# Expert retrieval that gathers v token by token, one tile behind u, and sums by narrow matmuls

### What is the reference?

```python
s = jnp.einsum('chpq,hpnq->chpn', q, sub_keys)
s_top, i_top = lax.top_k(s, P_TOPK)
cand = s_top[:, :, 0, :, None] + s_top[:, :, 1, None, :]
best, j = lax.top_k(cand.reshape(cand.shape[0], P_HEADS, P_TOPK * P_TOPK), P_TOPK)
e = (jnp.take_along_axis(i_top[:, :, 0], j // P_TOPK, axis=-1) * P_KEYS
     + jnp.take_along_axis(i_top[:, :, 1], j % P_TOPK, axis=-1))
gate = jax.nn.softmax(best.astype(jnp.float32), axis=-1)
u = jnp.take(u_tab, e, axis=0)
hid = jax.nn.gelu(jnp.einsum('cd,chkd->chk', xc, u), approximate=False)
vsel = jnp.take(v_tab, e, axis=0)
return jnp.einsum('chk,chkd->cd', gate * hid, vsel)
```

### What does the change do?

- u of a tile is gathered and multiplied as before. v of that tile is gathered during u of the next tile, so the stage starts with 128 slots of u alone and ends with 128 gathers of v alone.
- A gather of v now brings the 128 experts of one token, one slot to a partition. For this the tile's row numbers, kept as floats in `w.places`, are turned by one PE transpose, and DVE copies them into `by_token`.
- The weights of a tile, tokens on partitions, are turned by one PE transpose once all are there. ACT writes them into `wide`: for each token a block of 32 columns, in which only the token's own column is not zero. Four tokens in turn belong to the four quarters of the output's partitions.
- For each token PE multiplies its block of 32 columns by the gathered rows in two matmuls of 512 columns (line 1788 of the changed kernel), into 32 partitions of PSUM. The diagonals and `diag` are gone.
- The sums of a tile are copied, turned and added to x while the next tiles are under way: three PSUM regions take turns, and DVE adds at i = 24 of the tile after.
- All loops are written out, without registers for slot numbers; `stage_rows` and the copies `hs`, `g16`, `gt` are gone.

The core of the diff:

```diff
-    def gather(eng, g, i, free, table, buf, landed):
-        off = bass.IndirectOffsetOnAxis(ap=stage.bitcast(U32)[:, i % GROUP:i % GROUP + 1], axis=0)
-        eng.wait_ge(free, g * GROUP + (i + 1))
...
+    def gather_u(eng, n):
+        if n % GROUP == 0:
+            eng.wait_ge(selected, n // GROUP + 1)
+        if n >= RING:
+            eng.wait_ge(u_free, n - RING + 1)
+        off = bass.IndirectOffsetOnAxis(ap=w.idx.bitcast(U32)[:, n:n + 1], axis=0)
+        eng.indirect_dma_start(ub[:, n % RING, :], None, ut, off).then_inc(u_in[n % RING], 16)
+    def token(n):
+        return 32 * (n % 4) + n % SLOTS // 4
+    def gather_v(eng, n):
...
+        if n >= RING:
+            eng.wait_ge(v_free, n - RING + 1)
+        off = bass.IndirectOffsetOnAxis(ap=by_token[t % 2].bitcast(U32)[:, token(n):token(n) + 1], axis=0)
...
+            for n in range(LEAD):
+                gather_u(eng, n)
+            for n in range(NT + P):
+                if n + LEAD < NT:
+                    gather_u(eng, n + LEAD)
+                if n >= P:
+                    gather_v(eng, n - P)
...
+                if t > 0:
+                    eng.wait_ge(v_free, t * P)
+                if t < TILES:
+                    eng.wait_ge(w_turned, t + 1)
+                    eng.wait_ge(zeroed, 1)
+                    eng.activation(wide[:, :, 0:32 * 32:33], m.bank(6)[:, 0:P].rearrange("p (j i) -> p j i", i=32),
+                                   ACT.Copy).then_inc(spread, 1)
...
-                        for j in range(2):
-                            mm = eng.matmul(m.bank(j), dg[:, r, :], vb[:, r, 512 * j:512 * j + 512], start=False, stop=False)
...
+                        j, k = n % 4, i // 4
+                        for c0 in (0, 512):
+                            mm = eng.matmul(m.ps[(t - 1) % 2][32 * j:32 * j + 32, c0:c0 + 512],
+                                            wide[:, j, 32 * k:32 * k + 32], vb[:, r, c0:c0 + 512],
+                                            start=(k == 0), stop=(k == 31))
```

More of the change, by code:

```diff
@@ L1455, in select_tables, with select_part @@
     w.best, w.place, w.part = m.take(PAIR, TOPK), m.take(PAIR, TOPK).bitcast(U32), m.take(PAIR, TOPK).bitcast(U32)
-    w.e, w.ex, w.rows, w.tot = m.take(PAIR, PAIR * TOPK), m.take(PAIR, TOPK), m.take(GROUP), m.take(PAIR)
+    w.e, w.ex, w.tot = m.take(PAIR, PAIR * TOPK), m.take(PAIR, TOPK), m.take(PAIR)
+    w.places = m.take(2 * SLOTS)
     return w
-def select_part(ch, w, g, part, shifted, exped, softmaxed):
+def select_part(ch, w, g, part, shifted, exped, softmaxed, lap=0):
     eng = ch.eng
@@ L1752, in _ @@
-                eng.tensor_tensor(xs, xs, sums, ALU.add).then_inc(dve, 1)
-                eng.wait_ge(dve, t * 2 + 2)
-                eng.sem_inc(x_out, 1)
+                                weights(eng, t, q - 1)
+                            if q % 2 == 0 and t + 1 < TILES:
+                                g = (t + 1) * GROUPS_T + q // 8
+                                select_part(ch, w, g, q % 8 // 2, shifted, exped, t * GROUPS_T + q // 8 + 1,
+                                            (t + 1) // 2 * 2 * SLOTS)
+                                if q % 8 == 6:
+                                    eng.sem_inc(selected, 1)
@@ new lines, in _ @@
+                    if i == 8 and t < TILES:
+                        eng.wait_ge(places_turned, t + 1)
+                        eng.tensor_copy(by_token[t % 2].bitcast(U32), m.bank(7)[:, 0:P]).then_inc(tokens_ready, 1)
+                    if i == 24 and t >= 2:
+                        eng.wait_ge(turned, t - 1)
+                        turned_sums = m.ps[2][:, :].rearrange("p (k c) -> p k c", c=P)
+                        sums = sm.rearrange("p (k c) -> p k c", c=P)
+                        gt = m.gate2[:, t - 2, :].unsqueeze(2).to_broadcast([P, KB, P])
+                        eng.tensor_tensor(sums, turned_sums, gt, ALU.mult).then_inc(dve, 1)
+                        eng.wait_ge(dve, 2 * (t - 2) + 1)
+                        xs = m.x[:, :, P * (t - 2):P * (t - 2) + P]
+                        eng.tensor_tensor(xs, xs, sums, ALU.add).then_inc(dve, 1)
+                        eng.wait_ge(dve, 2 * (t - 2) + 2)
+                        eng.sem_inc(x_out, 1)
@@ L1756, in _ @@
+                if t < TILES:
+                    weights(eng, t, QT - 1)
         @block.scalar
         def _(eng):
-            with eng.Fori(0, TILES) as t:
-                with eng.Fori(0, GROUPS_T) as tg:
-                    g = t * GROUPS_T + tg
-                    for q in range(QS):
+            for t in range(TILES + 1):
+                for q in range(QT):
+                    if t < TILES:
                         a = slice(SUB * q, SUB * q + SUB)
-                        eng.wait_ge(hid_done, g * QS + (q + 1))
+                        eng.wait_ge(hid_done, t * QT + q + 1)
```

184 lines of the change are left out of this document (74 added, 110 removed).

### What did one profiled run look like?

How to read it: one execution, slowest core, us unless ns; L and a number is a source line. 1 busy time by engine, 2 the same in 40 slices (tenths; PEclk the granted TensorE clock), 3 DMA queues, 4 the chain that set the end, 5 groups by cost and what they waited for, 6 DMA issues and landing times. The chain is left out here.

```text
span 9253.9 us, 95340 instructions
## 1 busy us (share of the span) xinstructions
PE 7315.0 (79%) x31078; PEld 4507.4 (49%) x31078; DVE 4618.2 (50%) x10131; ACT 1801.1 (19%) x3910; POOL 3234.3 (35%) x3073
## 2 busy tenths in 40 slices
PE   6888888889867676776678888889898677666766
PEld 2777776745433222222237777777454322222322
DVE  1555544550375555555525554555304755555555
ACT  1232222210111111111112222221101111111111
POOL 0001001100027777777601100101000377777775
PEclk8999998999988888888889999999998888888888
DMA  3000000112139999999830000001111499999997
GB/s 136 16 9 9 9 9 10 30 35 60 42 107 372 349 366 352 350 363 347 317 131 9 9 9 9 13 14 30 39 52 49 171 367 349 347 357 346 368 336 283
DMA packets 627068, 1521.21 MB, mean 164 GB/s; under 512 B 56546, under 2 KB 285560, under 8 KB 626808
## 3 DMA queue, kind: packets, MB, share of 16 engines
q0 software_dynamic: 368640, 1342.34, 39.0%
q1 hardware_dynamic: 257600, 174.74, 6.2%
q10 hardware_dynamic: 568, 0.22, 0.0%
HBM read 1513.43 MB, written 3.67 MB: 164 GB/s over the span
## 5 line engine op out<-in xcount | busy, mean ns | idle before, releaser
L1793 PE MATMUL ps<-arena 128*128 128x512 f32 x5120 | 2622.3, 671 | 1118.9 <-ACT arena L1686 1116.8
L1793 PEld LDWEIGHTS ps<-arena 128*128 128x128 f32 x5120 | 1075.0, 215 | 2667.7 <-ACT arena L1686 1356.4
L1732 DVE CUSTOM_DVE_ANT_0 arena<-arena 128x1024 f32<-128x1024 f32 x1280 | 1555.5, 1227 | 1314.6 <-DMA arena<-peer_u,arena 1295.0
L424 PE MATMUL ps<-h,w 128*128 128x512 f32 x5056 | 1474.9, 452 | 310.0 <-issue 131.1
L1667 POOL DMA_INDIRECT arena<-peer_v,arena x1280 | 1437.9, 1123 | 417.9 <-issue 339.7
L1667 POOL DMA_INDIRECT arena<-peer_u,arena x1280 | 1373.8, 1073 | 514.6 <-issue 329.3
L424 PEld LDWEIGHTS ps<-h,w 128*128 128x128 f32 x5056 | 811.9, 199 | 966.4 <-issue 903.1
L690 POOL MEMSET arena<- 64x640 f32 (+1 forms) x80 | 44.7, 559 | 1853.0 <-POOLq L83 1849.4
L1764 ACT ACTIVATE arena<-arena 128x4 f32<-128x4 f32 x320 | 66.1, 207 | 2949.1 <-DVEq L1737 2949.1
L966 DVE TENSOR_TENSOR arena<-ps,level 128x512 f32<-128x512 f32 (+1 forms) x480 | 273.3, 601 | 478.6 <-PE ps L757 476.2
L763 PE MATMUL ps<-arena 128*128 128x128 f32 x3200 | 409.4, 285 | 51.9 <-DVE arena L966 51.9
(11 more groups left out here) (288 smaller groups left out, 8761.6 us busy)
## 6 DMA issues: line engine op xcount, KB each, us to landing
w<-w_in SPq DMA_DIRECT2D x132, 512.0 KB, 4.0
arena<-ada_w SPq DMA_DIRECT2D x24, 2048.0 KB, 12.2
arena<-peer_u,arena POOLq DMA_INDIRECT x1280, 6.1
arena<-peer_v,arena POOLq DMA_INDIRECT x1280, 6.2
w<-peer_wq SPq DMA_DIRECT2D x32, 512.0 KB, 6.6
w<-w_a_out SPq DMA_DIRECT2D x16, 512.0 KB, 3.6
w<-w_out SPq DMA_DIRECT2D x16, 512.0 KB, 3.8
w<-w_b_out SPq DMA_DIRECT2D x16, 256.0 KB, 2.6
```

The lines of the kernel that those rows point to most:

```text
L424: mm = eng.matmul(psum[:, c0:c0 + n], m.w[:, slot, k, :], src[:, k, c0:c0 + n], start=(k == 0), stop=(k == KB - 1))
L1732: eng.tensor_tensor_reduce(ub[:, r, :], ub[:, r, :], hs, 1.0, 0.0, ALU.mult, ALU.add, hid[:, i:i + 1]).then_inc(u_free, 1)
L1793: mm = eng.matmul(m.bank(j), dg[:, r, :], vb[:, r, 512 * j:512 * j + 512], start=False, stop=False)
```

### How long did it take before?

| | us |
|---|---|
| median of 3 runs | 9255.38 |
| lowest and highest run | 9252.94, 9255.59 |
| span of the profiled execution | 9253.9 |
| PE busy in it (matmuls) | 7315.0 |
| DVE busy | 4618.2 |
| ACT busy | 1801.1 |
| POOL busy | 3234.3 |
| 1280 products with u, line 1732, busy | 1555.5 |
| 5120 matmul records with v, line 1793, busy | 2622.3 |

### What did the forecast say?

The prediction took DMA transfers as the bound inside a tile. Per layer, 217.8 + 1450.8 + 188.5 + 10.7 = 1867.8 us against 1895.2 and 1912.5, 72 us less in all: 9183 us, range 9110 to 9300.

### Did it help?

New time over old: 0.977, so faster.

The changed kernel takes 9039.12 us (median of 4, 9025.92 to 9076.32) against 9255.49 (9252.94 to 9261.96), a ratio of 0.977 with a 95% interval of 0.9752 to 0.9788: 216 us less, three times the 72 us of the forecast and outside its range.

The account below looks back on a forecast made before the run.

Parts of the forecast that it names:

- what bounds the kernel now: Inside a tile: DMA engines, busy 98%, set 2.86 us a pair; POOL could issue a gather every 1.24 us.
- u alone: Start of the stage, only u gathered: 125 slots at DVE's 1.71 us plus first landing, 217.8 us a layer.
- Both tables: Middle stretch, u and v in turn: 508 pairs at 2.86 us, 1451 us a layer, without tile-boundary waits.
- two wins of POOL: Middle stretch: no row-number copies, no 4-slot lag before v is freed; at best 29 us, counted as nothing.
- v alone: Last 132 gathers: transfers at 1.43 us each, 188.5 us a layer; PE's three records, 1.29 us, stay below.
- The end: After the last gather: landing, last token, then copy, turn, scale and add, 10.7 us a layer.
- Pieces in series: Rival, chance 0.25: with only v gathered, PE needs 1.72 us a token; 9260 us, no change.
- Slower gathers of v: Rival, chance 0.12: memory serves v's by-token addresses worse; 9365 us if transfers of v take 10% longer.
- The lower clock: Rival, chance 0.03: PE falls to 1.2 GHz, 3.44 us a token in the middle stretch; about 10300 us.
- The better fed middle stretch: Rival, chance 0.10: DMA at 100% while both tables are gathered, 2 x 29 us more gain; 9126 us.

Follow-up runs that it names:

- run 11: Changed kernel plus one 128x16 copy on POOL every 16 pairs of the middle stretch, result unused: 9084.73 us.
- run 4: Kernel before with only POOL's program written out: no row-number copies, loop or register operations on POOL; 9183.54 us.
- run 1: Changed kernel with the four selection parts also put into the last tile, result unused: 9081.73 us.
- run 2: Changed kernel with a tile's tokens in plain order, so 32 in a row write the same quarter: 9137.17 us.
- run 3: Changed kernel with v gathered by slot again, with 128x128 diagonals, still one tile behind u: 9151.08 us.
- 12: Changed kernel with DVE's product replaced by a plain sum of u, multiplication by x left out: 8854.36 us, one run.
- 13: Rows in PSUM: changed kernel with ACT copying the tile's row of x into PSUM as the product's second input: 8874.42 us.
- run 9: Changed kernel without the choice of experts for tiles 1 to 4; tile 0's rows and gates serve all: 8838.3 us.
- The fillers: Changed kernel with extra DVE instructions four times per 32 slots in the last tile where u and v are both gathered; short copies: 9041 us.
- 14: Kernel of 13 with the selection's one-hot compare, product and sum in bfloat16 instead of float32: 8864.96 us.

### Why was the prediction wrong?

**The step that failed** is in "what bounds the kernel now": POOL could issue faster, "a gather holds it for 0.94 us at the median", so the transfers set the pace. The median hid a skewed distribution. The rows had gathers of 2.018 us beside a median of 0.939; the means in the middle of the stage are 1.061 and 1.100. And the first window was enough: 277.77 us busy and 263 instructions with 0.30 us ahead of each are 356.7 of 360 us. POOL was full. The DMA share of 0.98 hid that, because the packets last longer in the records where gathers are issued late: a packet of 4 KiB takes 173 ns on average in the window from 2940 of the changed kernel and 164 ns with rows in PSUM. Most of the former take 159 ns, but 3 in 100 over 250 ns; of the latter 1 in 1000 does. What the runs showed in place of the step: a gather holds POOL for 1.10 us on average in the middle of the changed kernel, with 0.30 us ahead 1.40, and so POOL's pace, 2.80 us a pair, is the kernel's; the transfers can do 2.57.

**u alone**: 217.4 and 217.1 us for 217.8. The sum of products, selection parts and weights held, and DVE is the bound there as forecast. POOL looks nearly full too, with 125.44 us busy and 98 x 0.30 us ahead, 154.8 of 160. But with rows in PSUM the same window holds nearly as many gathers (96) with POOL busy for 90.79 us, and u alone takes 215 us, about as long. The window in the changed kernel and with rows in PSUM:

```profile
2740.00:2900.00 160.00, 0.00 (x0) 0.00 (x0) 152.24 (x331) 13.34 (x33) 125.44 (x98) 0.50 0.91 316
2740.00:2900.00 160.00, 0.00 (x0) 0.00 (x0) 152.24 (x328) 13.34 (x33) 90.79 (x96) 0.50 0.89 317
```

**Both tables**: forecast 1451, "at best 2%" less; measured 1400. Of the two wins of POOL that I priced at nothing, the copies are worth 0.74 us each by run 11. There were 40 a layer, 59 us in both layers together, most of the 69 of run 4. "Find the DMA engines already at 98%" was the wrong cover: nothing covered them. 102 of the 136 us that the sum was off lie here. About 47 of them are the copies that would have stood in this stretch (63 at 0.74 us, an estimate from run 11), and about 30 the selection left out of the last tile, for which the sum had no term (run 1's stretches of both tables by POOL's starts, 1416.1 and 1413.7, less the 1400.1 and 1399.2 here). The rest is not split further.

**v alone**: 168 and 168.9 us for 188.5. The mechanism and the overlap of quarters were right (runs 2 and 3 show the alternative, 217 and 223); the term was mis-sized by the same false ceiling, 1.43 us a gather where the transfers need 1.28. PE's three records, 1.29, are now as long as they, and PE is busy for 154.39 of 155 us; which of the two sets the pace here no run separates. 40 us of the error.

**The end**: 14.3 and 14.1 us for 10.7. PE still had seven tokens to do when POOL issued its last gather, some 3.7 us more than the landing and one token of the forecast.

**The rivals.** Pieces in series: refuted in the changed kernel, and its condition and price confirmed by run 2. Slower gathers of v: refuted, 408 GB/s with v alone, the highest of all stretches. The figure of the Trainium skill, DMA: Bandwidth & Descriptors, section Latency and other measured facts, for a row pitch of 512 KiB leaves no mark here. The lower clock: refuted, 0.98 to 1.00 is granted in the middle, 0.50 only where PE does nothing. The better fed middle stretch (9126) pointed the right way but was capped by the 98%.

**Why the change gains.** It takes work off the engine that is the bound: copies, loop and register operations on POOL, 69 us. It leaves out the selection in the last tile, 43 us by run 1. It removes the four waits at tile boundaries and pays for them with u alone, in which DVE is the bound, and with v alone; at PE's 1.72 us a token the two sides are about even (run 3: 33 us, with those 43 in it). The quarters in turn make v alone cheap, 98 us. By token alone: 14 us, about the spread of the runs. The forecast had the direction right, but 69 and 43 of the 216 us come from things that it priced at nothing or did not have.

**What stays shown and open.** Shown, by runs 12 and 13 against their rival: a product with both inputs in SBUF lengthens a gather that starts inside it, and with one input in PSUM, or as a sum of one input, it does not. Not every instruction of one input is free of it: 27 gathers that started inside a one-input copy of 128x1024 lasted 1.15 us (the filler of long copies). The selection costs the middle stretch mainly through this: with the selection in place and the products harmless the pair is 2.57 us. That it does so by shifting products against gathers, which without it settle where a gather starts as a product ends (run 9: 223 of 232 such starts with under 0.4 us left, at the median 0.21), is read from the trace and was not set by hand. The fillers fit it: gathers over 1.25 us are 7 of 231 without a filler, 20 or 21 with short copies and 44 to 49 with copies of 128x256 and 128x1024 and with compares. Open: why fifteen short copies leave this rhythm nearly alone and ten of 128x256 do not, and why v alone takes 174 to 179 us in runs 12 to 14 against 169.

The Trainium skill, SBUF — State Buffer, section Who interferes with whom, has the rule that I should have weighed: a VectorE instruction with two SBUF inputs contends with a GpSimd instruction that reads SBUF, and the ports that the two share are an exclusive lock. The traces agree: a gather reads its row numbers from SBUF, and it waits for the product's end. The same section infers that a tensor_tensor spares the making of descriptors, which needs only the write side; for these gathers the measurement says otherwise (1.24 us inside a tensor_tensor of 128x512 and up to 1.90 on average inside a product, against 0.94).

### What carries over to other kernels?

An engine whose busy time plus its fixed gap ahead of each instruction fills a window is the first suspect, whatever the DMA share says: count with the mean, not the median, and look at the maximum. The sum alone does not prove it: with rows in PSUM the window from 2940 gives 271.47 + 287 x 0.30 = 357.6 of 360 us while POOL runs ahead of the transfers, and only the next, 345.6, shows its slack. Proof is a run that takes work off the engine or adds some, as runs 4, 11 and 13 do. Where POOL issues gathers, look at what DVE runs when they start; a two-input instruction there can be given one operand in PSUM, which here was worth 165 us for one copy a tile. And price work removed from a full engine at its full length before assuming that something covers it.

### What was not expected of the hardware?

- Gathers of 128 rows of 4 KiB flow at 408 GB/s with both tables in turn or with v alone, and at 367 when POOL is held up, with a DMA share of 1.02 or 1.03 and of 0.98.
- A gather on POOL takes 0.94 us if nothing is in its way, and up to 1.99 us if it starts in a product with both inputs in SBUF.
- PE overlaps the last record of a token with the first of the next where they write different quarters of the partitions: 1.28 instead of 1.72 us a token of four records.
- A product with one input in PSUM takes as long as one with both in SBUF, 1.22 us.
